# A two-layer decoder trunk on one core: layers written out, first slab ahead of the handshake, side input's folds spread

**Profiler page.** One profiled execution on the slowest core, in us unless ns is written; L12 is line 12 of the kernel. 1 busy time (PEld: TensorE's weight loads), 2 busy tenths in 40 slices (PEclk: granted clock), 3 DMA queues, 4 the chain that ended last, 5 costly groups with the idle time before them and its releaser, 6 DMA issues.

```text
span 3633.3 us, 60513 instructions
## 1 busy us (share of the span) xinstructions
PE 3479.5 (96%) x19938; PEld 3269.8 (90%) x19938; DVE 2801.3 (77%) x5793; ACT 1537.9 (42%) x2330; POOL 1272.6 (35%) x1052
## 2 busy tenths in 40 slices
PE   7999999999998999999989999999999989999998
PEld 6877799999998999988978777999999989999997
DVE  6357588888887888878663675888988878988886
ACT  4334433336664333333443444333466633333333
POOL 0000002217774456666000000121277735566640
PEclk9999999999999999999999999999999999999999
DMA  3200244458889999999322002444588899999992
GB/s 140 82 18 1 70 145 144 147 175 286 301 300 362 379 364 383 364 360 360 132 94 76 13 1 76 148 147 148 181 292 298 297 363 380 382 386 381 376 344 95
DMA packets 267572, 816.56 MB, mean 225 GB/s; under 512 B 24960, under 2 KB 107264, under 8 KB 263808
## 3 DMA queue, kind: packets, MB, share of 16 engines
q1 hardware_dynamic: 93888, 341.34, 26.4%
q0 software_dynamic: 73728, 268.47, 19.5%
q10 hardware_dynamic: 99776, 204.50, 15.6%
HBM read 711.44 MB, written 102.76 MB: 224 GB/s over the span
## 4 chain that ended last, share of the span: by engine, by line
PE 67%; DMA 15%; DVE 9%; issue 5%; POOL 3%; ACT 1%; DVEq 1%; ACTq 0%; POOLq 0%; SPq 0%
PE bank L448 18%; PE bank L449 17%; PE bank L450 17%; DMA gath<-slabs,rows_of 10%; PE bank L1479 5%; DMA gath<-u_rows,rows_of 4%; POOL gath L614 2%; PE bank L1242 2%; DVE acc L2152 2%; DVE wlo L445 2%; PE bank L499 1%; DVE act_w L2113 1%; DVE w_lo L2118 1%; PE bank L1435 1%; PE bank L475 1%
## 5 line engine op out<-in xcount | busy, mean ns | idle before, releaser
L445 DVE TENSOR_TENSOR wlo<-raw,whi 128x1024 fp32r<-128x1024 f32 x628 | 793.4, 1264 | 354.4 <-ACT whi L394 323.3
L448 PE MATMUL bank<-act_hi,whi 128*128 128x384 f32 (+1 forms) x2848 | 1011.6, 355 | 5.9 <-ACT hst L912 2.9
L449 PE MATMUL bank<-act_lo,whi 128*128 128x384 f32 (+1 forms) x2848 | 999.7, 351 | 0.0
L450 PE MATMUL bank<-act_hi,wlo 128*128 128x384 f32 (+1 forms) x2848 | 999.5, 351 | 0.0
L394 ACT ACTIVATE whi<-raw 128x1024 fp32r<-128x1024 f32 x628 | 666.0, 1061 | 472.6 <-PE bank L450 439.3
L448 PE MATMUL bank<-w_hi,whi 128*128 128x384 f32 x2048 | 698.1, 341 | 50.9 <-DVE w_lo L2118 50.8
L450 PE MATMUL bank<-w_hi,wlo 128*128 128x384 f32 x2048 | 692.1, 338 | 0.0
L449 PE MATMUL bank<-w_lo,whi 128*128 128x384 f32 x2048 | 692.0, 338 | 0.0
L606 POOL TENSOR_TENSOR onehot<-onehot,cidx 128x800 f32<-128x800 f32 x56 | 123.9, 2244 | 1482.1 <-DVEq L2003 1482.1
L614 POOL DMA_INDIRECT gath<-slabs,rows_of x256 | 489.1, 1911 | 298.8 <-DVE acc L2152 256.0
L448 PEld LDWEIGHTS bank<-act_hi,whi 128*128 128x128 f32 x2848 | 538.0, 189 | 39.3 <-ACT hst L912 3.9
(11 more groups left out here) (325 smaller groups left out, 4036.0 us busy)
## 6 DMA issues: line engine op xcount, KB each, us to landing
raw<-slabs SPq DMA_DIRECT2D x640, 512.0 KB, 3.8
hidden_dram<-hst ACTq DMA_DIRECT2D x256, 192.0 KB
gates_dram<-stage ACTq DMA_DIRECT2D x24, 2048.0 KB
h_sb<-hidden_dram ACTq DMA_DIRECT2D x64, 768.0 KB
g_sb<-gates_dram ACTq DMA_DIRECT2D x32, 1536.0 KB
gath<-u_rows,rows_of POOLq DMA_INDIRECT x256
gath<-slabs,rows_of POOLq DMA_INDIRECT x256
res<-x_t SPq DMA_DIRECT2D x2, 1024.0 KB, 7.0
```

Source lines behind the costliest of these rows:

```text
L445: nc.vector.tensor_tensor(wlo[k][:], raw[k][:], whi[k][:].bitcast(F32), ALU.subtract).then_inc(s_slab_lo, 1)
L448: nc.tensor.matmul(out, a_hi, b_hi, start=first, stop=False)
L449: nc.tensor.matmul(out, a_hi, b_lo, start=False, stop=False)
L450: return nc.tensor.matmul(out, a_lo, b_hi, start=False, stop=last)
```

**Timings so far.**

- median of 3 runs: 3620.98 us (3609.09 to 3628.1)
- profiled execution: 3635.11 us, span 3633.3 us
- TensorE busy: 3479.5 us (96%)
- VectorE busy: 2801.3 us (77%)
- ScalarE / GpSimd busy: 42% / 35%
- mean granted TensorE clock: 0.977
- one low split of a slab, `wlo` on VectorE: 1264 ns
- one dot product, `gath` x `lo_spare` on VectorE: 1218 ns

**Task.**

```python
for i in range(DEPTH):                      # DEPTH = 2, T = 512 tokens, D = 1024
    xn = rms_norm(h, ln_mix_g[i])
    proj = xn @ w_in[i]                     # 28 column slabs of 128, and 8 columns more
    h = h + concat([diff_attention(...), gated_deltanet(...)]) @ w_out[i]
    h = h + peer(rms_norm(h, ln_ffn_g[i]), ...)      # dense over 16384 experts, or by gathered rows
    e = rms_norm(p[i] @ ple_wp[i], ple_norm_g[i])    # the side input
    h = h + sigmoid(h @ ple_wg[i]) * e
return rms_norm(h, final_norm_g)
```

**Change tried.** The Python-level loop replaces the hardware loop over layers on all engines; the handshake stays between the two layers only, with counts that go up instead of being cleared. Slabs 0 and 1 of a layer are split ahead of the handshake, in places 2 and 3, and slab 0 is multiplied ahead of it too. At the start six matmuls into an unused bank run as soon as the first high part is there. The last layer prepares no next one. The side input's folds go from step 8 to steps 7 to 10, its sums from step 9 to 11, its spread from 11 to 13, its scaling from 12 and 13 to 14 and 15.

```diff
+FIRST_SLOT = (2, 3, 0, 1)
+        def first_product(pe, lap):
+            pe.wait_ge(next_lo, 2 * lap + 1)
+            product(pe, FIRST_SLOT[0], bank[0][:], x_hi, x_lo, fresh=lap * KD, lows=x_lo_ready).then_inc(next_used, 1)
...
# GpSimd
-            with pool.Fori(0, DEPTH) as layer:
+            for layer in range(DEPTH):
...
-                pool.wait_ge(layer_end, 4)
+                if layer == DEPTH - 1:
+                    break
+                pool.wait_ge(layer_end, 4 * (layer + 1))
                 pool.nop()
                 first = per_layer[0].num
                 pool.sem_clear(range(first, first + len(per_layer)))
-                pool.sem_clear(layer_end)
                 pool.sem_inc(layer_go, 1)
-                pool.wait_ge(layer_seen, 4)
-                pool.nop()
-                pool.sem_clear(layer_go)
-                pool.sem_clear(layer_seen)
...
# ScalarE
                     if k == 1:
-                    next_slab_hi(act, 0)
+                    first_hi(act, 0, 0)
+            first_hi(act, 1, 0)
...
-                    if i == KD - 2:
-                        next_slab_hi(act, layer + 1)
+                    if KD - 3 <= i <= KD - 2 and layer < DEPTH - 1:
+                        first_hi(act, i - (KD - 3), layer + 1)
...
-                next_high(act, KD - 1)
+                if layer < DEPTH - 1:
+                    next_high(act, KD - 1)
                 next_square(act, KD - 1, layer + 1)
...
# TensorE
-            with pe.Fori(0, DEPTH) as layer:
-                slab_product(pe, 0, 0, bank[0][:], x_hi, x_lo, layer * KD, lows=x_lo_ready)
-                pe.wait_ge(consts_loaded, 16)
+            pe.wait_ge(x_hi_ready, 1)
+            for _ in range(6):
+                nc.tensor.matmul(bank[7][:], x_hi[:, 0, 0:P], x_hi[:, 0, :], start=True, stop=True)
+            first_product(pe, 0)
+            pe.wait_ge(consts_loaded, 16)
+            for layer in range(DEPTH):
                 norm_sums(pe, "in", 1, x_sq, layer)
...
-                    if x == 9:
+                    if x == 11:
                         norm_sums(pe, "ple", 1, e_sq)
-                    if x == 11:
+                    if x == 13:
                         norm_spread(pe, "ple", 1)
...
-                pe.wait_ge(S["layer_res"], KD)
+                if layer == DEPTH - 1:
+                    break
+                pe.wait_ge(S["wg_evac"], RING + 1)
                 pe.sem_inc(layer_end, 1)
-                pe.wait_ge(layer_go, 1)
-                pe.sem_inc(layer_seen, 1)
-            norm_sums(pe, "in", 1, x_sq, DEPTH)
+                first_product(pe, layer + 1)
+                pe.wait_ge(layer_go, layer + 1)
+            norm_sums(pe, "fin", 1, x_sq, DEPTH)
...
# VectorE
-                    if x == 8:
-                        fold_squares(dve, "ple", e_sq, range(1, KD))
-                    if x == 10:
+                    if 7 <= x <= 10:
+                        fold_squares(dve, "ple", e_sq, range(2 * x - 13, min(2 * x - 11, KD)))
+                    if x == 12:
                         norm_rs(dve, "ple", 1)
-                    if x in (12, 13):
+                    if x in (14, 15):
```

More of the change, by code:

```diff
@@ L339, in trunk @@
         next_lo = sem("next_lo")
+        next_used = sem("next_used")
         layer_end = sem("layer_end")
         layer_go = sem("layer_go")
-        layer_seen = sem("layer_seen")
         out_ready = sem("out_ready")
@@ L366, in trunk @@
         s_slab_hi, s_slab_lo, s_used = S["slab_hi"], S["slab_lo"], S["slab_used"]
-        NORM = {"in": (8, 1), "qk": (8, 8), "mix": (8, 8), "ffn": (8, 1), "ple": (8, 1)}
+        NORM = {"in": (8, 1), "qk": (8, 8), "mix": (8, 8), "ffn": (8, 1), "ple": (8, 1), "fin": (8, 1)}
         order = list(NORM)
@@ L385, in nth, with slot_free @@
             return order.index(use)
+        def slot_free(n, slot):
+            return n - 1 if slot is None and n in (RING, RING + 1) else n - RING + 1
         def split_hi(act, n, slot=None):
@@ L391, in split_hi, with first_hi, first_lo @@
             act.wait_ge(slab_loaded[k], n // RING * 16 if slot is None else (n - slot) * 4)
-            if slot is not None or n >= RING:
-                act.wait_ge(s_used, n - RING + 1)
+            act.wait_ge(s_used, slot_free(n, slot))
             nc.scalar.activation(whi[k][:], raw[k][:], ACT.Copy).then_inc(s_slab_hi, 1)
[L396 to L414, removed]
+        def first_hi(act, n, lap):
+            k = FIRST_SLOT[n]
+            act.wait_ge(first_loaded[n], lap * 16 + 16)
+            nc.scalar.activation(whi[k][:], raw[k][:], ACT.Copy).then_inc(s_slab_hi if n > 1 else next_hi, 1)
+        def first_lo(dve, n, lap):
+            k = FIRST_SLOT[n]
+            if n > 1:
+                dve.wait_ge(s_slab_hi, n + 1)
+            else:
+                dve.wait_ge(next_hi, lap * 2 + n + 1)
+            nc.vector.tensor_tensor(wlo[k][:], raw[k][:], whi[k][:].bitcast(F32),
+                                    ALU.subtract).then_inc(s_slab_lo if n > 1 else next_lo, 1)
         def next_high(act, k):
@@ L442, in split_lo @@
             dve.wait_ge(s_slab_hi, n + 1)
-            if slot is not None or n >= RING:
-                dve.wait_ge(s_used, n - RING + 1)
+            dve.wait_ge(s_used, slot_free(n, slot))
             nc.vector.tensor_tensor(wlo[k][:], raw[k][:], whi[k][:].bitcast(F32), ALU.subtract).then_inc(s_slab_lo, 1)
@@ L450, in three_pass, with slab_product, product @@
             return nc.tensor.matmul(out, a_lo, b_hi, start=False, stop=last)
-        def slab_product(pe, n, slot, out, hi, lo, fresh=None, width=T, lows=None, aside=None):
+        def slab_product(pe, n, slot, out, *operands, **more):
             pe.wait_ge(s_slab_lo, n + 1)
+            product(pe, slot, out, *operands, **more).then_inc(s_used, 1)
+        def first_product(pe, lap):
+            pe.wait_ge(next_lo, 2 * lap + 1)
+            product(pe, FIRST_SLOT[0], bank[0][:], x_hi, x_lo, fresh=lap * KD, lows=x_lo_ready).then_inc(next_used, 1)
+        def product(pe, slot, out, hi, lo, fresh=None, width=T, lows=None, aside=None):
             for k in range(KD):
@@ L462, in slab_product @@
                                   k == 0, k == KD - 1)
-            last.then_inc(s_used, 1)
+            return last
         def norm_sums(pe, use, groups, sq, lap=None):
             for g in range(groups):
-                if use == "in":
+                if lap is not None:
                     pe.wait_ge(x_folded, lap * (KD - 1) + KD - 1)
@@ L564, in _ @@
             sp.dma_start(res[:, 0:4, :], x_t[:, 0:4, :]).then_inc(x_loaded[0], 16)
-            sp.dma_start(raw[0][:], slabs[0, 0]).then_inc(first_loaded[0], 16)
+            sp.dma_start(raw[FIRST_SLOT[0]][:], slabs[0, 0]).then_inc(first_loaded[0], 16)
             sp.dma_start(res[:, 4:KD, :], x_t[:, 4:KD, :]).then_inc(x_loaded[1], 16)
@@ L568, in _ @@
             for n in range(1, RING):
-                sp.dma_start(raw[n][:], slabs[0, n]).then_inc(first_loaded[n], 16)
-            with sp.Fori(0, DEPTH) as layer:
+                sp.dma_start(raw[FIRST_SLOT[n]][:], slabs[0, n]).then_inc(first_loaded[n], 16)
+            for layer in range(DEPTH):
                 sp.dma_start(wba[:], w_ba[layer]).then_inc(S["small_loaded"], 16)
-                with sp.Fori(0, N_SLABS // RING - 1) as q:
+                for n in range(RING, 2 * RING):
+                    sp.wait_ge(s_slab_lo, n - 1 if n < RING + 2 else n - RING + 1)
+                    sp.dma_start(raw[n % RING][:], slabs[layer, n]).then_inc(slab_loaded[n % RING], 16)
+                with sp.Fori(1, N_SLABS // RING - 1) as q:
                     for k in range(RING):
@@ L578, in _ @@
                     sp.dma_start(raw[n % RING][:], slabs[layer, n]).then_inc(slab_loaded[n % RING], 16)
+                if layer == DEPTH - 1:
+                    break
                 sp.wait_ge(S["e_scaled"], KD)
[L580 to L584, removed]
+                sp.dma_start(par[:], params[layer + 1]).then_inc(par_loaded, 16)
+                for n in range(RING):
+                    sp.wait_ge(s_slab_lo, N_SLABS - RING + n + 1)
+                    sp.dma_start(raw[FIRST_SLOT[n]][:], slabs[layer + 1, n]).then_inc(first_loaded[n], 16)
                 sp.wait_ge(S["layer_res"], KD)
                 sp.sem_inc(layer_end, 1)
-                sp.wait_ge(layer_go, 1)
-                sp.sem_inc(layer_seen, 1)
+                sp.wait_ge(layer_go, layer + 1)
             for k in range(0, KD, 2):
@@ L592, in _ @@
             sp.wait_ge(out_stored, KD // 2 * 16)
-            for n in range(RING):
-                sp.wait_ge(first_loaded[n], (DEPTH + 1) * 16)
         @block.gpsimd
@@ L659, in _ @@
             act.wait_ge(consts_loaded, 16)
[L660 to L663, removed]
+            for layer in range(DEPTH):
+                act.sem_inc(s_slab_hi, 2)
+                first_hi(act, 2, layer)
                 norm_std(act, "in", 1, 1.0 / D)
@@ L1070, in _ @@
```

(83 more changed lines are left out.)

**After the run.** The edit saved 0.72% of the run time.

The median falls from 3620.57 us (5 runs) to 3597.38 us (5 runs, 3590.6 to 3604.14). The ratio is 0.9928, 95% interval 0.9908 to 0.9949: 18 to 33 us faster, 26 in the middle. The profiled execution took 3603.66 us, span 3601.9 us; that of before had a span of 3633.3 us, so the two traces differ by 31.4 us, more than the medians. Granted clock: 0.977 before, 0.979 after.

The account below looks back on a forecast made before the run. TensorE, busy 96% of the span, was taken to set the end, so only its gaps could be won. Terms of 6.5 + 10 + 4 + 11, about 32 us of 3621, gave likeliest 3589 us, range 3575 to 3606.

Parts of the forecast that it names:

- Boundary: Between the two layers: sums at 1835.05 should start near 1825, slab 0 multiplied during the handshake, no loop closed; about 10 us.
- 1 us of new wait: At the layer boundary: the next split and the norm's chain leave perhaps 1 us of new wait.
- Side input: TensorE's two waits for the folds, 13.6 us, and slower matmuls after each: at most 17 us, counted as 11.
- a wait for a split: At the side input: VectorE busy 9.75 of 10 us, folds spread, not removed, so part of the wait returns.
- Start: First norm sums: from 28.81 to about 22, product run as low parts arrive; gain about 6 to 7 us.
- End: From ScalarE's last high part (3614.86) to the sums, 5.5 us: only a square and a fold remain; about 4 us won.
- Writing out the layers: Whole program: doubles in length, but each layer's instructions are passed once either way; charged nothing.

**Why the prediction was right and where it was not.**

The time forecast was 3589 us, in a range of 3575 to 3606; 3597.38 us was measured. The direction and the place of the gain were right, and the forecast gain of 32 us was too large: 26 by the ratio, 23 by the medians. The main cause of the gain is that TensorE no longer stops at the boundary of the layers: 9.7 us of idle before, none after, and the stretch around it is 11.8 us shorter. Next comes the stretch with the side input, shorter by 9.3 us on the traces' mean, where TensorE stops for less time; start and end give 3.6 and 2.5 us. Together 27.2 us, within the interval of 18 to 33. The terms were forecast at 10, 11, 6.5 and 4 us: three came out short and the boundary over, so a part of the misses cancels in the total.

**Boundary: right, a little more than forecast.** The step was that the first slab of layer 2 is multiplied while the handshake runs and that no loop is closed after it, for 10 us. The stretch from the last product of layer 1's gate to the third chunk of slab 1 went from 20.5 to 8.7 us. With the product put behind the handshake, and the layers still written out, it took 15.7 us: 4.4 us of idle, then eleven matmuls at a granted clock of 0.50, the lower level of 1.2 GHz, where the changed kernel has 1.00. So 7.0 us come from the product ahead, part of them the clock that it keeps up, which the forecast had not counted. Of the other 4.8 us, 4.1 are the way round VectorE's hardware loop: before, slab 0 waited for a signal that VectorE gives at the head of its loop, 4.2 us behind the end of GpSimd's clearing, and with the layers written out it started 0.05 us behind it. Another 1.2 us come from VectorE reporting to the handshake without waiting for its last fold, which the forecast did not name, and 0.5 us are lost again to a slower product. The 1 us of new wait that was allowed for the norm's chain did not appear.

**Side input: mechanism half right, 9.3 us instead of 11.** Putting the old order of folds, sums and spread back made the tail's last stretch 97.5 and 97.8 us in the two layers; with the new order the changed kernel's take 94.2 and 92.4, and four more in two other runs (the first slab put behind the handshake; TensorE kept busy at start and end) 92.0 to 92.7. That is 4.6 us a layer on the mean, of which about 3 are shorter waits at the sums; the rest is not traced. By the medians the old order costs 6.3 us (3603.70 against 3597.38), with intervals that overlap. The forecast counted 11 us of at most 17, where its own terms, 13.6 us of wait and about 2 us of slower matmuls behind each of two waits, add up to 17.6. Two of its steps failed. It let the slower clock behind each stop go with part of the stop; TensorE still waits 4.7 us a layer at the sums (2.8 to 5.0 in all six layers with the new order), and the clock falls as before (0.56 in the window of 10 us around it, 0.55 before); in all six layers but one the sums' matmuls took a median of 352 ns, as in the kernel before. And it put the rest of the wait down to VectorE's busy time, to come back as a wait for a split. The busy share that it read, 9.75 of 10 us, was of a window some 16 us behind the sums; at the stop it was 9.48. With the seven folds left out, TensorE still waited 2.7 and 3.6 us at the sums, and most of the time that VectorE saved went into longer waits for gathered rows: 10.1 and 9.7 us instead of 6.5 and 5.3. The reading that fits is that VectorE, which takes two gathered tiles a step in order, goes there at the pace of the gathers, and that its high busy share hid that. GpSimd, which issues the gathers, waits in turn for places that VectorE frees (15.9 to 18.5 us in the same four stretches), and no run changed the gathers alone, so which of the two sets the pace of the pair is not shown.

**Start: the sums were foreseen, the clock was not; 3.6 us instead of 6.5.** The forecast said that the sums would move from 28.8 to about 22 us; they came at 22.22. But the gain was counted at the sums, and TensorE had then been idle for 3.58 us behind a product that ended early. The eight small matmuls took 1.84 us instead of 0.79, and from 22 to 27 us the granted clock was 0.50, so that the third chunk of slab 1 started at 28.1 us, only 3.6 earlier than before (31.7). With 14 matmuls into an unused bank put into that gap the clock stayed at 1.00, and from the sums to the third chunk it took 3.2 us instead of 5.9. These 2.7 us are nearly all of the 2.9 that are missing.

The Trainium skill (TensorE: Matmul & The Clock Gate, What's actually happening) lists two states of the clock that one will see, 1.2 and 2.4 GHz. The trace of this one core agrees: a matmul of 512 columns starts 0.43 us after the one before it (granted clock 0.50), or 0.23 (granted clock 1.00), and hardly anything between.

**End: a misread row; 2.5 us instead of 4.** The forecast took the high part at 3614.86 us for the last one. It was the one before; the last started at 3616.45, behind the gate's sigmoid and VectorE's product and sum, which are needed in any case. So the way from the last product to the sums still holds a sigmoid, a product, a sum, a square and a fold, 3.9 us after and 6.4 before, and not a square and a fold alone. In this gap too the clock falls; with TensorE kept busy through it the end took 14.7 us instead of 16.5.

**Writing out the layers** was charged with nothing. No trace shows a cost: the busy time of TensorE is 3479.1 us after and 3479.5 before, and each layer between its ends is 6.8 us shorter, not longer. A cost of a few us, below the scatter of like stretches (see the last section), would not show. It brought a gain instead, the 4.1 us of VectorE's loop at the boundary; a kernel of before with the layers written out and nothing else was not run.

**What to carry to other kernels.**

Fill a handshake with a product whose operands are ready, and measure the gain at the next full-speed product and not at the next event: an engine that comes to its wait earlier, and waits longer there, can give a good part back through its clock. Where one engine follows another step by step, ask what sets the pace of the one behind (here most likely gathered rows, under a busy share of over 90%) before its work is spread or cut. When a chain is shortened, write down each link between the last fixed event and the end, by its operand's number, since two pieces of one line look alike.

**What the runs showed that was not expected.**

The clock does not answer to the length of a gap alone. At the end of the changed kernel TensorE was idle for 3.54 us and the sums then took 1.87 us; with the side input put back it was idle for 3.54 us at the same place, and the sums took 1.05 us, at the full clock, and only the spread behind them 2.07. In two further runs the same 3.54 us were followed by sums of 1.21 and 1.84 us.

The mixer's stretch, the same code in all six traces, from the first norm sums of the mixer's heads to the first score of the experts, took from 314.2 to 324.7 us in the twelve layers. Its many short waits seem to let the clock fall now and then; no run tested that. The slowest and the fastest, over 140 us of the second layer that lie 97 us behind the first of those sums in both:

```profile
2016.00:2156.00 140.00, 132.01 (x850) 109.25 (x851) 97.44 (x255) 55.27 (x152) 0.00 (x0) 0.90 0.00 1
```

is the kernel without the folds, and

```profile
2020.10:2160.10 140.00, 131.27 (x882) 105.24 (x882) 100.04 (x259) 60.56 (x160) 0.00 (x0) 0.96 0.00 1
```

the one with the side input put back: a mean granted clock of 0.90 against 0.96, with 850 matmuls in one and 882 in the other. The value stage, from its first to its last high-high matmul, took from 566 to 580 us in the same layers. Such scatter is why two single traces can differ by 31.4 us where the medians differ by 23: in these two the value stages are 9.8 us shorter after, both layers together, and the mixer's stretches 3.2 us longer, which the change does not account for.
